# A two-layer mixer and mixture-of-experts block: routing tile by tile, router products turned, modulation vectors by DMA

### Which function is being tuned?

```python
# per layer, after the mixers: m = concat(ret, gla, dif) @ w_out
# x = x + gate1 * rms_norm(m, g_post_mix)
# t = modulate(rms_norm(x, g_pre_ffn), shift2, scale2)
# x = x + gate2 * rms_norm(moe_ffn(t, ...), g_post_ffn)
def moe_ffn(t, w_router, router_bias, w_eg, w_eu, w_ed, w_sg, w_su, w_sd):
    n_tok, d = t.shape
    scores = jax.nn.sigmoid(t.astype(jnp.float32) @ w_router.astype(jnp.float32))
    sel = scores + router_bias.astype(jnp.float32)
    grp = sel.reshape(n_tok, N_GROUPS, N_EXPERTS // N_GROUPS)
    grp_score = lax.top_k(grp, 2)[0].sum(-1)
    _, g_idx = lax.top_k(grp_score, TOPK_GROUPS)
    g_mask = jax.nn.one_hot(g_idx, N_GROUPS, dtype=jnp.float32).sum(-2) > 0
    e_mask = jnp.repeat(g_mask, N_EXPERTS // N_GROUPS, axis=-1)
    _, e_idx = lax.top_k(jnp.where(e_mask, sel, -jnp.inf), TOP_K)
    w = jnp.take_along_axis(scores, e_idx, axis=-1)
    w = w / jnp.sum(w, axis=-1, keepdims=True) * ROUTED_SCALE

    n_pairs = n_tok * TOP_K
    flat_e = e_idx.reshape(-1)
    ...
    # each chosen expert: hb = silu(xb @ w_eg[e]) * (xb @ w_eu[e]); y = hb @ w_ed[e]
    # routed = sum over a token's 6 experts of y * w
    shared = (jax.nn.silu(t @ w_sg) * (t @ w_su)) @ w_sd
    return shared + routed
```

### Which lines change?

- The modulation vectors are no longer spread by TensorE products. VectorE copies them together, a DMA stores them to DRAM, and another loads them back to all partitions once the last attention scores are read (their room is that of the queries and keys).
- The router products have the router's weights as the stationary side, with the tokens streaming: even and odd slices of the contraction go to two halves of the partitions, ScalarE copies the result, and one product with a table "fold" adds the halves and turns them back. In layer 0 those of tiles 0 and 1 stand among the output products of tiles 2 and 3.
- VectorE chooses groups and experts for each tile by itself (`choose`), and works out its weights by itself (`weigh`).
- The shared expert's gate and up products are cut in two by tokens, and stand around the router products and the small products. The banks of these products come from pools of their own.
- ScalarE copies the transposed tile before, not after, it takes the second root mean square.
- Routing has scratch of its own, in the room of the constant table "levels", which layer 1 loads again before its mixers (2 MB).
- The one-hot tables of the rounds are made by one instruction for six, and the factor moves to the other table.

```diff
-        rsc = hreg[:, 3072:4096]
+        ws_at = COFF["levels"][0]
+        ws = cst[:, ws_at:ws_at + 4096]
+        sm, rsc = ws[:, 0:320], ws[:, 320:1344]
+        OH_all, PR_tile, rTs = ws[:, 1344:2880], ws[:, 2880:3264], ws[:, 3264:3392]
...
-        uses, where, turn = [0] * 8, {}, {"g": 0, "l": 0, "m": 0}
-        pools = {"g": (0, 1, 2, 3, 4, 5), "l": (6,), "m": (7,)}
+        uses, where, turn = [0] * 8, {}, {"g": 0, "l": 0, "m": 0, "t": 0, "s": 0}
+        pools = {"g": (0, 1, 2, 3, 4, 5), "l": (6,), "m": (7,), "t": (0, 1, 7), "s": (2, 3, 4, 5)}
...
+                if l:
+                    pe.wait_ge(sem("levels_again"), 16)
...
-                pe.wait_ge(sem(f"gained{l}"), 1)
-                for j in (GT1, SC2, SH2):
-                    for s in streams(l):
-                        broadcast(j, s, ("bc", l, j, s))
...
+                def router(t, pool="g"):
+
+                    taken(pe, ("t3", l, t, 0))
+                    taken(pe, ("t3", l, t, 1))
+                    b = bank_of(pe, ("rT", l, t), pool)
+                    for k in range(KO):
+                        last = mm(b[k % 2 * NE:k % 2 * NE + NE, 0:P], wr[:, l, k, :], mixT[:, k, t * P:(t + 1) * P],
+                                  start=(k < 2), stop=(k >= KO - 2))
+                    done(last, ("rT", l, t))
+
+                def router_back(t, pool="g"):
+
+                    taken(pe, ("rT", l, t))
+                    b = bank_of(pe, ("rt", l, t), pool)
+                    done(mm(b[:, 0:NE], rTs, const("fold"), start=True, stop=True), ("rt", l, t))
...
                     taken(pe, ("t2", l, t, 0))
                     taken(pe, ("t2", l, t, 1))
-                    for half in range(2):
-                        b = bank_of(pe, ("m", l, half, t))
-                        for k in range(KO):
-                            last = mm(b[:, :], mixT[:, k, t * P:(t + 1) * P], w2[half][:, k, :], start=(k == 0), stop=(k == KO - 1))
-                        done(last, ("m", l, half, t))
+                    out_products(t, 0, 0, KO)
+                    if t >= 2:
+                        router(t - 2)
+                    out_products(t, 1, 0, 2)
+                    if t >= 2:
+                        router_back(t - 2)
+                    out_products(t, 1, 2, KO)
                     if t == 0:
...
-                rt = bank_of(pe, ("rt", l))
-                for t in range(nt):
-                    if t == nt - 1:
-                        h2_T(t)
-                    taken(pe, ("t3", l, t, 0))
-                    taken(pe, ("t3", l, t, 1))
-                    for k in range(KO):
-                        last = mm(rt[:, t * NE:(t + 1) * NE], mixT[:, k, t * P:(t + 1) * P], wr[:, l, k, :],
-                                  start=(k == 0), stop=(k == KO - 1))
-                done(last, ("rt", l))
...
+                def shared_gate_up(m, w, c0, c1, k0, k1):
+                    key = ("sh", l, m, w)
+                    if c0 == k0 == 0:
+                        bank_of(pe, key, "s")
+                    b = bank[where[key][0]]
+                    for k in range(k0, k1):
+                        last = mm(b[:, c0:c1], wgu[:, w, k, :, m], mixT[:, k, c0:c1], start=(k == 0), stop=(k == KO - 1))
+                    if c1 == ntok and k1 == KO:
...
-
-                shared_gate_up(0, 0)
-                shared_gate_up(0, 1)
+                for t in range(cut // P):
+                    taken(pe, ("t3", l, t, 0))
+                    taken(pe, ("t3", l, t, 1))
+                shared_gate_up(0, 0, 0, cut, 0, KO)
+                router(nt - 2, "t")
+                shared_gate_up(0, 1, 0, cut, 0, 4)
+                router_back(nt - 2, "t")
+                shared_gate_up(0, 1, 0, cut, 4, KO)
+                h2_T(nt - 1, "t")
+                shared_gate_up(1, 0, 0, cut, 0, 4)
+                router(nt - 1, "t")
+                shared_gate_up(1, 0, 0, cut, 4, 6)
+                router_back(nt - 1, "t")
+                shared_gate_up(1, 0, 0, cut, 6, KO)
+                shared_gate_up(1, 1, 0, cut, 0, KO)
...
-                pe.wait_ge(sem(f"masked{l}"), 1)
-                b = bank_of(pe, ("rank", l))
+                pe.wait_ge(sem(f"masked{l}"), nt)
+                b = bank_of(pe, ("rank", l), "t")
                 for t in range(nt):
                     for n, u in enumerate(range(t + 1)):
...
-                shared_gate_up(1, 0)
+                shared_gate_up(0, 0, cut, ntok, 0, 4)
...
-                shared_gate_up(1, 1)
+                shared_gate_up(0, 0, cut, ntok, 4, KO)
+                shared_gate_up(0, 1, cut, ntok, 0, KO)
                 pe.wait_ge(sem(f"ended{l}"), 1)
-                b = bank_of(pe, ("be", l))
+                b = bank_of(pe, ("be", l), "t")
...
+                shared_gate_up(1, 0, cut, ntok, 0, KO)
+                shared_gate_up(1, 1, cut, ntok, 0, KO)
...
+            def vectors_wide(l):
+
+                sp.wait_ge(sem("modg_ready"), l + 1)
+                rows = bcd[l].rearrange("(v p k) -> p v k", p=P, k=KO)
+                sp.dma_start(rows, modg[:, :].rearrange("p (v k) -> p v k", k=KO)).then_inc(sem("bc_stored"), 16)
+                sp.wait_ge(sem("bc_stored"), 16 * (l + 1))
+                product(sp, ("ds", l, nt_of(l) - 1, 3, 1))
+                sp.dma_start(qkreg[:, :], bcd[l].partition_broadcast(P)).then_inc(sem("bc_loaded"), 16)
+
...
+                    if item == ("out", l, 1):
+                        vectors_wide(l)
                     if l and m == 1:
                         rows_back(l - 1)
+                        sp.dma_start(ws, consts[:, ws_at:ws_at + 4096]).then_inc(sem("levels_again"), 16)
...
@@ -1253,25 +1309,30 @@
                         copy(mixT[:, half * 4:half * 4 + 4, t * P:(t + 1) * P],
                              product(act, key)[:, :].rearrange("p (k n) -> p k n", k=4), key)
 
-                for v, j in enumerate((GT1, SC2, SH2)):
-                    for s in streams(l):
-                        read_row(bc[:, v, s, :], ("bc", l, j, s))
+                def read_router(t):
+                    key = ("rT", l, t)
+                    copy(rTs, product(act, key)[:, 0:P], key)
+                    key = ("rt", l, t)
+                    copy(rsc[:, t * NE:(t + 1) * NE], product(act, key)[:, 0:NE], key, func=ACT.Sigmoid)
 
                 for t in range(nt):
                     for half in range(2):
                         key = ("m", l, half, t)
                         copy(mix[:, t, half * 512:(half + 1) * 512], product(act, key)[:, :], key)
+                        if half == 0 and t >= 2:
+                            read_router(t - 2)
                     if t == 0:
                         read_mix_T(nt - 1)
                     taken(act, ("m", l, 0, t))
                     taken(act, ("m", l, 1, t))
                     root_mean_square(mix[:, t, :], tmp[:, 3072:4096], 8 + 2 * t, f"rms2_{l}")
+                    if t:
+                        read_h2_T(t - 1)
                     act.wait_ge(sem(f"x_mid{l}"), t + 1)
                     root_mean_square(Xt[:, t, :], tmp[:, 2048:3072], 16 + 2 * t, f"rms3_{l}")
-                    if t:
-                        read_h2_T(t - 1)
+                read_router(nt - 2)
                 read_h2_T(nt - 1)
-                copy(rsc[:, 0:nt * NE], product(act, ("rt", l))[:, 0:nt * NE], ("rt", l), func=ACT.Sigmoid)
+                read_router(nt - 1)
 
...
+
+                def vectors_flat(n):
+
+                    dve.wait_ge(sem(f"{'modded' if n else 'gained'}{n}"), 1)
+                    V.tensor_copy(modg[:, :].rearrange("p (j s k) -> p j s k", j=3, s=2),
+                                  mods[:, n, GT1:SC2 + 1].rearrange("p j k s -> p j s k")).then_inc(sem("modg_ready"), 1)
...
                     mod_gains(l + 1, (SC1, GT1, SC2, GT2), "modded")
-                    dve.sem_inc(sem(f"gained{l + 1}"), 1)
-
-                for s in streams(l):
-                    for j in (GT1, SC2, SH2):
-                        taken(dve, ("bc", l, j, s, 0))
-                        taken(dve, ("bc", l, j, s, 1))
+                    dve.wait_ge(sem("bc_stored"), 16 * (l + 1))
+                    vectors_flat(l + 1)
...
+                def choose(t):
+
+                    taken(dve, ("rt", l, t))
...
+                    link(TT(sel, sig[:, t], rbias[:, l * NE:(l + 1) * NE], ALU.add))
+                    for n in range(NGRP):
+                        last = V.max(sc8[:, n * 8:(n + 1) * 8], sel[:, n * 8:(n + 1) * 8])
+                    link(last)
+                    link(TT(gs.unsqueeze(2), top[:, :, 0:1], top[:, :, 1:2], ALU.add))
+                    link(V.max(gm, gs))
+                    link(V.max_index(gi8[:, t * 8:(t + 1) * 8], gm, gs))
+                    link(V.tensor_copy(gif, gi8[:, t * 8:(t + 1) * 8]))
+                    eq = PR_tile[:, 0:NGRP * TOPG].rearrange("p (g k) -> p g k", k=TOPG)
```

(146 more changed lines are left out.)

54 lines of the change are left out of this document (17 added, 37 removed).

### What does the profiler show before the change?

One profiled execution on the slowest core, in us unless ns is written; L12 is line 12 of the kernel. 1 busy time (PEld: TensorE's weight loads), 2 busy tenths in 40 slices (PEclk: granted clock), 3 DMA queues, 4 the chain that ended last, 5 costly groups with the idle time before them and its releaser, 6 DMA issues.

```text
span 2141.4 us, 23453 instructions
## 1 busy us (share of the span) xinstructions
PE 1771.7 (83%) x8328; PEld 890.5 (42%) x8328; DVE 500.4 (23%) x1112; ACT 455.6 (21%) x862; POOL 185.3 (9%) x310
## 2 busy tenths in 40 slices
PE   5999987889888998888787499968788878788783
PEld 2444653455433443333333255545533333333331
DVE  1001354534501110101001701364500000001014
ACT  2301233643111111111111411144211111111111
POOL 0000000000011111111111000000011111111110
PEclk9999988998999999999999699979889999999997
DMA  9212544806189999999996412100589999999963
GB/s 350 99 39 79 198 157 159 314 11 259 40 343 408 369 417 418 380 415 410 417 371 261 165 57 101 41 0 31 232 320 417 414 410 401 407 392 367 416 269 138
DMA packets 142362, 561.76 MB, mean 262 GB/s; under 512 B 23578, under 2 KB 24292, under 8 KB 107108
## 3 DMA queue, kind: packets, MB, share of 16 engines
q1 hardware_dynamic: 119828, 520.08, 61.2%
q0 software_dynamic: 22464, 40.94, 5.1%
q10 hardware_dynamic: 16, 0.00, 0.0%
HBM read 610.23 MB, written 41.94 MB: 305 GB/s over the span
## 4 chain that ended last, share of the span: by engine, by line
PE 59%; DMA 25%; DVE 6%; issue 4%; ACT 4%; SPq 2%; POOLq 0%; DVEq 0%; POOL 0%; ACTq 0%
DMA wreg<-in_w_exp_up 21%; PE bank L853 19%; PE bank L425 7%; PE bank L431 7%; PE bank L874 5%; PE bank L740 4%; PE bank L764 2%; DMA wreg<-in_w_mod 2%; PE bank L401 2%; SPq L989 2%; DVE areg L1811 1%; PE bank L841 1%; PE bank L839 1%; DMA wreg<-in_w_in 1%; PE bank L526 1%
## 5 line engine op out<-in xcount | busy, mean ns | idle before, releaser
L853 PE MATMUL bank<-wreg,hreg 128*64 128x512 f32 x1152 | 276.4, 635 | 62.0 <-DMA wreg<-in_w_exp_up 60.8
L853 PE MATMUL bank<-qkreg,hreg 128*64 128x512 f32 x576 | 277.8, 639 | 57.2 <-issue 57.2
L853 PE MATMUL bank<-vreg,hreg 128*64 128x512 f32 x576 | 278.3, 640 | 0.0
L853 PEld LDWEIGHTS bank<-wreg,hreg 128*64 128x64 f32 x1152 | 92.6, 147 | 242.5 <-issue 242.5
L1766 DVE TENSOR_TENSOR tmp<-tmp,bank 128x256 f32<-128x256 f32 x72 | 30.4, 422 | 669.4 <-ACT tmp L1300 669.4
L853 PEld LDWEIGHTS bank<-qkreg,hreg 128*64 128x64 f32 x576 | 82.5, 147 | 232.1 <-issue 232.1
L1300 ACT ACTIVATE tmp<-bank 128x256 f32<-128x256 f32 x72 | 27.7, 384 | 622.9 <-PE bank L853 622.9
L425 PE MATMUL bank<-hreg,wreg 128*128 128x512 f32 (+2 forms) x416 | 159.8, 543 | 0.0
L431 PE MATMUL bank<-wreg,hreg 128*128 128x512 f32 (+1 forms) x384 | 157.0, 568 | 1.6 <-DMA wreg<-in_w_in 1.6
L874 PE MATMUL bank<-wreg,tmp 128*64 128x512 f32 x576 | 131.5, 597 | 24.0 <-issue 22.7
L874 PE MATMUL bank<-qkreg,tmp 128*64 128x512 f32 x288 | 130.2, 595 | 24.5 <-issue 24.5
(11 more groups left out here) (260 smaller groups left out, 2063.4 us busy)
## 6 DMA issues: line engine op xcount, KB each, us to landing
wreg<-in_w_exp_gate SPq DMA_DIRECT2D x72, 1024.0 KB
wreg<-in_w_exp_up SPq DMA_DIRECT2D x72, 1024.0 KB
wreg<-in_w_exp_down SPq DMA_DIRECT2D x72, 1024.0 KB
wreg<-in_w_mod SPq DMA_DIRECT2D x22, 2048.0 KB, 9.1
qkreg<-in_w_exp_gate SPq DMA_DIRECT2D x36, 1024.0 KB
qkreg<-in_w_exp_up SPq DMA_DIRECT2D x36, 1024.0 KB
qkreg<-in_w_exp_down SPq DMA_DIRECT2D x36, 1024.0 KB
vreg<-in_w_exp_gate SPq DMA_DIRECT2D x36, 1024.0 KB
```

What stands on the lines that cost most here:

```text
L853: last = mm(bank[2 + h][i * SLOTS:(i + 1) * SLOTS, :].rearrange("p (a n) -> p a n", a=2), xT[:, k, i * SLOTS:(i + 1) * SLOTS], w[i][:, :, ...
```

### How long did it take before?

| | |
|---|---|
| time, median of 3 runs | 2146.71 us |
| the profiled execution's own time | 2143.25 us |
| its span | 2141.4 us |
| TensorE busy | 1771.7 us (83%) |
| TensorE weight load busy | 890.5 us (42%) |
| VectorE busy | 500.4 us (23%) |
| ScalarE busy | 455.6 us (21%) |
| GpSimd busy | 185.3 us (9%) |
| HBM read | 610.23 MB |
| granted TensorE clock, mean | 0.925 of full |

### Did it help?

New time over old: 0.9908, so faster.

The changed kernel took 2126.79 us (median of 4 runs, 2125.62 to 2131.70) where the kernel before took 2147.58 us (4 runs): a ratio of 0.9908, interval 0.9892 to 0.9924, 20.8 us less by the medians. The forecast was 2119 us with a range of 2110 to 2132.

What follows compares the result with a forecast made beforehand. The prediction took TensorE to bound the stretch from the mixers to the expert loop. From 2146.7 us it took 18 (layer 0) and 10 (layer 1), giving 2118.7, called 2119 us, range 2110 to 2132.

Steps and rivals of the forecast that it cites:

- That what the stretch loses moves everything behind it: From the mixers to the expert loop, time lost by TensorE's line shifts everything behind it; the loop itself is not touched.
- That the DMA in place of the broadcasts hides: Layer 0: the 3 MB DMA can start about 25 us before VectorE first needs a vector, so it should hide.
- Layer 0, 18 us by the rank products: Layer 0: broadcasts (11.4 us) and a 3.2 us router wait go; rank products start near 522 us, not 540.12.
- That the stretch behind the rank products breaks even and the first weights move with the last shared product: Layer 0: halved shared products about 1.5 us dearer, fewer one-hot instructions; about even; first expert weights' load follows last shared product.
- Layer 1, 10 us: Layer 1: broadcasts' 7.15 us go, about 2 us reappear, 6.73 us wait halves, 128-column products cost some 2 us.
- The sum: Whole kernel: 2146.7 less 18 for layer 0 and 10 for layer 1 gives 2118.7 us, called 2119.

### Why was the prediction right, and where a term was wrong?

The main cause of the measured 20.8 us is layer 0, where TensorE's line ahead of the expert loop became shorter by the 96 products that spread the modulation vectors, 11.3 us, and by the turned router products, with their folding 4.8 us for four tiles where they had been 10.6. Counted from the transposes of the last mixed tile ahead of the output products, its rank products came 18.0 us sooner (85.6 us after them, 103.6 before), its expert loop 13.4 us sooner (14.9 and 15.8 in two more traces with the same code in that layer), and the loop kept its length. With TensorE spreading the vectors again the kernel took 2139.9 us. With the choice of experts put back behind the output products, all else as changed, it took 2144.1 us, no faster than before within its interval: the choice tile by tile is dearer, and has to be covered for the gain to arrive. No run undid the router's form alone; its share is read from the two traces.

What brought the rank products forward, in us of TensorE's line from that mark, from the start of one group of instructions to the start of the next (less than zero is later):

| | layer 0 | layer 1 |
|---|---|---|
| products that spread the vectors, gone | 11.3 | 7.0 |
| router products, turned | 5.8 | 3.6 |
| waits behind the output products | 0.6 | -1.7 |
| shared products ahead of the rank products | 1.0 | -0.8 |
| transposes, with the copy behind the first | 0.9 | -0.1 |
| output products | -1.5 | -3.0 |
| together | 18.0 | 5.0 |

**That what the stretch loses moves everything behind it: right.** The loop of layer 0 lasted 569.6 us before and 570.1 after, that of layer 1 544.4 and 543.8, and in four more kernels 570.0 to 571.4 and 541.9 to 543.7. Though the DMA is busy for nine tenths of it, the loop gave nothing of the earlier begin back.

**That the DMA in place of the broadcasts hides: right.** The output products followed the transposes directly and no wait behind them names it. In layer 0 the load was issued at 431.2 us and landed 10.8 us later, and VectorE first read a vector at 461.3. The 2 MB of constants loaded again cost nothing to be seen: from the end of layer 0's loop to the transposes of layer 1's first mixed tile it was 299.8 us before and 299.9 after.

**Layer 0, 18 us by the rank products: right in size.** The estimate was that they start near 522 us; they started at 526.98, in an execution that came to the output products 4.8 us later than that of before, so at 522.2 by its clock. With the broadcasts back they came 11.7 us later, with the choice of two tiles behind the output products 13.1. The two add to more than 18 because the choice tile by tile is dearer in itself (26 us of VectorE instead of 16) and was wholly covered before, when the rank products followed the shared ones without a wait. In one chain it took 12.0 us up to the mask; begun where the last tile's choice now begins, 80.6 us after the mark, it would end near 92.6 us, so choosing by tiles is worth an estimated 7 us here, which no run tests.

Not every part of the 18 came as forecast, and that the sum did is partly luck: the waits of 3.2 and 0.8 us for the router's transposed tiles went, but 2.2 us for the shared expert's weights and 1.2 for the choice came in their place, and the first output tile took 1.05 us more in a slow stretch that the broadcasts had filled; the router's gain of 5.8 us made up for it.

**That the stretch behind the rank products breaks even and the first weights move with the last shared product: too hopeful by 4.6 us in this trace, by 2.8 and 3.0 in the two others.** From rank to the last shared product it took 45.3 us instead of 43.2, with 32 half-width passes at 277 ns each, at a granted clock of 0.81, where 16 of the same form took 233 at full clock a little earlier. From there to the first expert product it took 12.2 us where it had been 9.7; the other changed kernels have 10.5 to 12.0 there. The load was issued at the same distance, but 3.84 MB had moved when the product began, at 317 GB/s, against 3.27 MB at 339; why was not found. So the 18 of the sum arrived as 13.4 to 15.8.

**Layer 1, 10 us: the step that failed; it gave 3.1 us.** The forecast took the broadcasts' 7.15 us off, less 2 us for a copy that shows (it showed as 1.1), and halved the router's 6.73 us wait. First, the broadcasts had filled a stretch in which TensorE runs slowly after idle time. Without them that stretch fell on the output products, which took 16.87 us instead of 13.90: 3 us of the 7 came back. With four idle products ahead of the transposes the clock stayed full, they took 13.97 us and the loop began 4.0 us sooner. Second, the wait was not halved: the router was now placed behind shared products whose weights weren't there, 4.16 us of waiting for the DMA, and 5.05 us more went on waiting for VectorE's choice, 9.2 us where it had been 7.5. With the router of the first tile ahead of those products the rank products came 2.2 us sooner after the last output tile. The forecast had looked at engines alone and not at when the shared weights are asked for, which is after half of the last output tile. Third, the shared gate and up products, cut to 128 columns, cost 5 us more and not some 2: 21.4 us in the whole layer where they had been 16.5. At full-clock pace (32 in 4.04 us, and of the old form 16 in 3.66) the cut alone is an estimated 1.5 us; the rest is slow clock, 0.50 of full while 24 of them took 5.4 us. So behind the rank products the layer took 25.6 us where it had been 23.7, at a granted clock of 0.80 against 0.93.

The Trainium skill, "TensorE: Matmul & The Clock Gate", section "What's actually happening", says that TensorE's array runs at 2.4 GHz or, behind idle time, at half of it. The trace agrees: granted 0.58 of full in the 7.1 us behind 4.1 idle us, and 1.00 once the idle time was filled.

**The sum.** 18 and 10 were forecast, 13.4 and 3.1 are what the one pair of traces shows at the loops' begins, 16.4 us, and the medians give 20.8 us, with 16 to 23 by the interval of the ratio. The 2119 us were 8 us too low. By this pair of traces layer 1's term was 6.9 us too large and layer 0's 4.6, which is 3.5 us more than the medians show; by the two other traces of layer 0 its part is 2.2 and 3.1. The range of 2110 to 2132 held 2126.79.

### What carries over to other kernels?

Work taken off an engine's line is worth its time only if what comes next can run at full speed and has its data: look at which instructions will inherit the slow clock behind an idle gap, and at when the next weights are asked for. Splitting a chain of small vector instructions by tiles made it dearer in all here (26 us instead of 16), and with two more of its four tiles uncovered the whole gain was gone: look whether every tile but the last has other products over it. When a stretch of 100 us is changed in a kernel of 2,100, compare it from mark to mark in the traces, since whole executions differ by as much as is at stake.

### What was not expected of the hardware?

In layer 1 the granted clock was still 1.00 in the idle 4.07 us and 0.58 in the 7.13 us after it: the price of idle time is paid by what follows. In layer 0, where the products ahead of the idle 4.0 us had run at a low clock too, it was 0.50 within the idle time already, and the first output tile lost 1.05 us and not 2.9. In layer 1, 3.60 us of products whose result nobody reads bought 2.9 us of the output products back. The turned router product, with 64 columns of weights standing and two halves of the contraction in two halves of the output's partitions, took 1.09 us a tile at full clock where the old form took 1.84, for the same 16 passes with twice the columns streaming; with the product that folds the halves together it is 1.42.
